# Eight pre-norms: row sums by transposed columns, or by two wide products with a matrix of ones

## The edit

The squares, added over tiles, are joined and split into an fp32r high and low part on VectorE. Two products of ones (128x128, fp32r) with these parts, 512 columns each, leave every token's sum on all partitions of a PSUM bank; they stand at the third K tile of the chunk behind the pair. ScalarE takes the root from PSUM into rstd (128x512), VectorE inverts it in place. The token sums at the pair's last K tile, the columns, the transposes and the copy go from the eight norms. The even and the odd mixer keep theirs, and the post-norms too.

```diff
@@ tiles
+        self.acc_hi, _ = at("acc_hi", [T], AC + T * 4, F32R)
+        self.acc_lo, _ = at("acc_lo", [T], SC, F32R)
+        self.ones_r, o = at("ones_r", [P], o, F32R)
@@ TensorE
+def spread_squares(pe, n, c):
+    n.skip(c.acc_ready, 5)
+    pe.wait_ge(c.ones_rounded, 1)
+    pe.wait_ge(c.acc_ready, n(c.acc_ready))
+    pe.matmul(c.m[1][:, :], c.ones_r[:, :], c.acc_hi[:, :], start=True, stop=False)
+    pe.matmul(c.m[1][:, :], c.ones_r[:, :], c.acc_lo[:, :], start=False, stop=True).then_inc(c.ssq_ready, 1)
@@ first_pair
     for k in range(KT):
-        if k == KT - 1:
-            sum_squares(pe, n, c)
         pe.wait_ge(c.h_hi_done, n(c.h_hi_done))
@@ ffn_in_tensor and nsa_tensor
     first_pair(pe, n, c, [group_slot(pe, n, c), extra_slot(n, c)])
-    chunk_products(pe, n, c, slot_after_extra(pe, n, c), c.h_hi, c.h_lo, KT, at={1: lambda: spread(pe, n, c)})
+    chunk_products(pe, n, c, slot_after_extra(pe, n, c), c.h_hi, c.h_lo, KT,
+                   at={2: lambda: spread_squares(pe, n, c)})
@@ ScalarE
+def norm_root(act, n, c):
+    n.skip(c.acc_ready, 2)
+    act.wait_ge(c.ssq_ready, n(c.ssq_ready))
+    act.activation(c.rstd[:, :], c.m[1][:, :], ACT.Sqrt, bias=c.eps, scale=1.0 / D).then_inc(c.std_ready, 1)
@@ ffn_in_scalar
     split_next(act, n, c)
     split_next(act, n, c)
-    norm_copy(act, n, c)
+    norm_root(act, n, c)
@@ nsa_scalar
     split_next(act, n, c)
-    n.skip(c.acc_ready, 2)
-    norm_std(act, n, c)
+    norm_root(act, n, c)
     act.wait_ge(c.nsa_free, n(c.nsa_free))
     act.dma_start(c.b_pos[:, :], a["pos"]).then_inc(c.pos_loaded, 16)
     act.dma_start(c.b_turn[:, :], a["b_turn"]).then_inc(c.turn_loaded, 16)
-    act.wait_ge(c.spread_ready, n(c.spread_ready))
-    act.activation(c.rstd[:, :], c.m[1][:, :], ACT.Copy).then_inc(c.rstd_copied, 1)
     split_next(act, n, c)
@@ VectorE
+def norm_inverse(dve, n, c):
+    dve.wait_ge(c.std_ready, n(c.std_ready))
+    dve.reciprocal(c.rstd[:, :], c.rstd[:, :]).then_inc(c.rstd_inverted, 1)
+    dve.wait_ge(c.rstd_inverted, n(c.rstd_inverted))
+def join_split(dve, n, c):
+    dve.wait_ge(c.acc_ready, n(c.acc_ready))
+    dve.tensor_tensor(c.acc[:, 0, :], c.acc[:, 0, :], c.acc[:, 1, :], ALU.add).then_inc(c.acc_joined, 1)
+    dve.wait_ge(c.acc_joined, n(c.acc_joined))
+    dve.tensor_copy(c.acc_hi[:, :], c.acc[:, 0, :]).then_inc(c.acc_joined, 1)
+    dve.wait_ge(c.acc_joined, n(c.acc_joined))
+    dve.tensor_tensor(c.acc_lo[:, :], c.acc[:, 0, :], c.acc_hi[:, :].bitcast(F32), ALU.subtract)\
+        .then_inc(c.acc_ready, 1)
@@ ffn_in_vector and nsa_vector
-    norm_recip(dve, n, c)
+    norm_inverse(dve, n, c)
@@ first_scalar
+    act.wait_ge(c.ones_loaded, 16)
+    act.activation(c.ones_r[:, :], c.ones[:, :], ACT.Copy).then_inc(c.ones_rounded, 1)
```

## What the kernel has to compute

```
def rms_norm(x, g):
    xf = x.astype(jnp.float32)
    return xf * lax.rsqrt(jnp.mean(xf * xf, -1, keepdims=True) + EPS) * g.astype(jnp.float32)

for layer in range(2):                       # first block
    x = x + mixer(rms_norm(x, norm_mix_g[layer]))          # even_mixer, then gla_mixer
    x = x + conv_ffn(rms_norm(x, norm_ffn_g[layer]))       # silu(conv(h @ w_gate)) * (h @ w_up) @ w_down
for l in range(2):                           # second block
    h = swiglu(rms_norm(x, ffn1_norm_pre[l]), ...)
    x = x + 0.5 * rms_norm(h, ffn1_norm_post[l])
    h = hybrid_mixer(rms_norm(x, mix_norm_pre[l]), ...)    # z = h @ w_in; compressed, selected, windowed attention
    x = x + rms_norm(h, mix_norm_post[l])
    h = swiglu(rms_norm(x, ffn2_norm_pre[l]), ...)
    x = x + 0.5 * rms_norm(h, ffn2_norm_post[l])
```

## The kernel as it stood

| what | us |
|---|---|
| measured, median of 3 (lowest to highest) | 3226.62 (3225.15 to 3226.7) |
| the profiled execution | 3221.78, span 3220.0 |
| TensorE busy | 3169.3 (98%) |
| VectorE, ScalarE, GpSimd busy | 1171.4, 1183.7, 1465.1 |
| root on columns L646, reciprocal on columns L752, copy of rstd L654 or L1935, each | 0.26, 0.18, 0.60 |
| first attention block: columns' root starts, rstd copy starts, VectorE's first take (L2082) starts | 1553.84, 1558.50, 1559.14 |
| same block: fourth chunk's first product; its w_lo ended | 1567.17; 1566.38 |
| fixed spacing of full products in a chunk | 0.227 |

### One profiled run, no edit

The page is one execution under the profiler, slowest core; times in us unless marked ns, Lnnn a source line. Parts: engine busy times, 40 slices in busy tenths (PEclk is TensorE's granted clock), DMA queues, the critical chain, the costliest instruction groups (busy, mean ns, idle before and its releaser), DMA issues.

```text
span 3220.0 us, 39171 instructions
## 1 busy us (share of the span) xinstructions
PE 3169.3 (98%) x15716; PEld 2599.8 (81%) x15716; DVE 1171.4 (36%) x1727; ACT 1183.7 (37%) x1424; POOL 1465.1 (45%) x1112
## 2 busy tenths in 40 slices
PE   8999999999999999999999999999999999999998
PEld 7878888888888888888776888888888877788887
DVE  5534431253443112211858522104221376742212
ACT  4544432444443223322428433224322243742322
POOL 4335544443544544444550454454444383154443
PEclk9999999999999999999999999999999999999999
DMA  4212222312222222222420222222222241022222
GB/s 150 79 53 105 101 94 105 109 66 79 93 103 91 105 105 91 104 92 105 145 91 14 79 92 104 92 105 92 97 98 105 79 167 69 20 87 100 96 103 93
DMA packets 46232, 302.53 MB, mean 94 GB/s; under 512 B 5392, under 2 KB 7440, under 8 KB 10784
## 3 DMA queue, kind: packets, MB, share of 16 engines
q1 hardware_dynamic: 41040, 292.79, 25.4%
q10 hardware_dynamic: 5072, 7.96, 0.8%
HBM read 296.54 MB, written 2.10 MB: 93 GB/s over the span
## 4 chain that ended last, share of the span: by engine, by line
issue 46%; POOL 35%; PE 16%; ACT 1%; DVE 1%; DMA 0%; POOLq 0%; SPq 0%; ACTq 0%; DVEq 0%
POOL w_lo L2368 35%; PE main L426 13%; PE main L1896 1%; PE main L568 1%; DMA stage<-in_w 0%; ACT b_p L2050 0%; DVE b_p L2272 0%; ACT b_pT L2042 0%; PE misc L486 0%; ACT w_hi L638 0%; DVE b_p L2247 0%; DVE y L888 0%; POOLq L97 0%; POOLq L2366 0%; PE main L527 0%
## 5 line engine op out<-in xcount | busy, mean ns | idle before, releaser
L2368 POOL TENSOR_TENSOR w_lo<-stage,w_hi 128x512 fp32r<-128x512 f32 x1104 | 1459.2, 1356 | 1720.8 <-ACT w_hi L638 1720.8
L426 PE MATMUL main<-h_hi,w_lo 128*128 128x512 f32 x2456 | 962.4, 392 | 5.3 <-POOL w_lo L2368 4.9
L426 PE MATMUL main<-h_lo,w_hi 128*128 128x512 f32 x2456 | 957.4, 390 | 0.0
L426 PE MATMUL main<-h_hi,w_hi 128*128 128x512 f32 x2456 | 957.3, 390 | 0.0
L638 ACT ACTIVATE w_hi<-stage 128x2048 fp32r<-128x2048 f32 x276 | 524.6, 1910 | 414.9 <-DMA stage<-in_w 414.1
L426 PEld LDWEIGHTS main<-h_hi,w_lo 128*128 128x128 f32 x2456 | 462.0, 188 | 108.1 <-issue 9.2
L426 PEld LDWEIGHTS main<-h_hi,w_hi 128*128 128x128 f32 x2456 | 461.9, 188 | 97.1
L426 PEld LDWEIGHTS main<-h_lo,w_hi 128*128 128x128 f32 x2456 | 462.1, 188 | 95.1 <-issue 0.5
L426 PE MATMUL main<-hid_hi,w_lo 128*128 128x512 f32 x1168 | 454.5, 389 | 0.0
L426 PE MATMUL main<-hid_hi,w_hi 128*128 128x512 f32 x1168 | 454.4, 389 | 0.0
L426 PE MATMUL main<-hid_lo,w_hi 128*128 128x512 f32 x1168 | 454.4, 389 | 0.0
(11 more groups left out here) (339 smaller groups left out, 3124.3 us busy)
## 6 DMA issues: line engine op xcount, KB each, us to landing
stage<-in_w SPq DMA_DIRECT2D x276, 1024.0 KB, 4.8
x<-in_xT SPq DMA_DIRECT2D x4, 512.0 KB, 7.5
out_x<-x ACTq DMA_DIRECT2D x4, 512.0 KB, 2.7
stage<-in_w SPq DMA_DIRECT2D x4, 256.0 KB, 7.8
b_r<-sq ACTq DMA_DIRECT2D x4, 256.0 KB, 6.8
b_r<-sq ACTq DMA_DIRECT2D x4, 255.5 KB, 8.4
ev_ws<-in_ev_ws ACTq DMA_DIRECT2D x1, 512.0 KB, 7.8
b_pos<-in_pos ACTq DMA_DIRECT2D x2, 256.0 KB, 2.7
```

What stands on the lines that cost most here:

```text
L426: last = pe.matmul(acc[:, m, :], w[a], r[b], start=start and k == 0 and j == 0, stop=stop and k == nk - 1 and j == 2)
L2368: last = e.tensor_tensor(c.w_lo[:, s, k:k + 2, :].rearrange("p k n -> p (k n)"), c.stage[:, s, k * CW:(k + 2) * CW], c.w_hi[:, s, k:k + 2, ...
```

## Forecast, written ahead of the run

TensorE, busy for 98% of the span, was taken to bound the kernel. The terms -2.7 - 0.9 + 0.3 + 8.4 summed to +5.1 us, so 3231.5 us was expected, between 3224 and 3237 us.

## Measured

Run time stayed within half a per cent, up by 0.26%.

The changed kernel took 3232.61 us (median of 14 runs, 3230.93 to 3235.06); beside it the kernel before took 3224.43 us (3222.63 to 3227.56). The ratio is 1.0026, with a 95% interval of 1.0018 to 1.0033: 8.2 us slower. The time lies in the range of 3224 to 3237 us; the change, +8.2 us, is larger than the forecast +5.1 us, and it falls in the class "slower by over 0.2%", which had been given 0.38 against 0.55 for "within 0.2%".

The account below looks back on a forecast made before the run.

Parts of the forecast that it names:

- The attention term: Two attention blocks: inverse root about 4.5 us later delays TensorE at the compression, less up to 0.9 us; +4.2 us twice, +8.4.
- strongest way to the other side: Behind the compression, where next chunks wait about 1 us for weights: slack swallows most attention delay; kernel takes about 3224 us.
- The cost of the reciprocal: On VectorE, at the norms: the 128x512 reciprocal takes about 3.3 us, instead of 0.18 us on columns.
- the third chunk behind a post-norm: Three feed-forward stages whose low weight part ends just ahead of TensorE: about 0.3 us gained in each, -0.9 us.
- The stages without a post-norm ahead: Three feed-forward norms keep the gross gain of about 0.9 us each from the removed token sums: -2.7 us.
- The transposes and the two wide products cancel: Third chunk on TensorE: removed transposes held it some 0.45 us, and the two wide products should cost the same.
- -2.7 + 0.3: Feed-forward: -2.7 us gained at three norms without a post-norm ahead; perhaps 0.3 us lost in all before the fifth chunk.
- -0.9: Term for three feed-forward stages behind a post-norm: about 0.3 us gained in each.

## Review

### Why the prediction was right in direction and range, and too small

**The main cause.** The kernel got 8.2 us slower because the inverse root comes about 5 us later into the two attention blocks, whose VectorE chain then makes TensorE wait at the compression of the keys. With only the two attention norms changed and the six feed-forward norms as before, the kernel was already 7.1 us slower (ratio 1.0024, 1.0014 to 1.0035). With only the feed-forward norms changed it was 3.3 us slower (1.0010, 1.0001 to 1.0019), of which the feed-forward stages of the profiled execution account for 1.45 us. VectorE's first take (the first finished PSUM bank times the inverse root) came 7.60 us behind the start of the third chunk (the one behind the first pair) in place of 2.63 us, and TensorE's wait at the compression went from 1.22 and 3.05 us to 5.2 us in both blocks. Asking for the sums two K tiles earlier, in all eight norms, put the kernel level with the one before (0.9994, 0.9985 to 1.0003): the attention blocks then lost 1.7 and 1.8 us in place of 4.27 and 4.41, and the two convolved feed-forward stages did better by 1.2 and 1.1 us than in the changed kernel.

**The attention term, +4.2 us for each of two blocks.** The mechanism is confirmed; the sum came out partly by luck. In the profiled executions the blocks lost 4.27 and 4.41 us. The first block lost 0.5 us at the third chunk's start and 4.3 us from there to the compression. The second lost 0.5 and only 2.5 us, since it had itself waited 3.05 us before, and 1.5 us more in one stretch at the low clock far behind the compression, which the trace of the kernel before does not have there and which also did not come with the attention norms alone changed (+2.97 us). The forecast rested on the first block, with its wait of 1.22 us. Without that stretch the two blocks lost 7.2 us, not 8.4, close to the 7.1 us of the medians with the attention norms alone changed.

**The clock.** It was not in the prediction at all. After 5.18 us of idleness the granted clock read 0.50 (1.2 GHz), and the compression's 48 products took 7.07 us instead of 5.53. Yet this 1.5 us cost nothing in the end: the kernel before waited for weights 1.04 us at the next chunk and 1.72 us within the compression of the values, the changed kernel 0 and 0.97 us, and the shift fell from +5.03 us behind the 48 products to +2.94 us at the end of the block. In the second block +8.63 fell to +7.05 us, what it had been (+7.10) ahead of the slow products. The prediction's strongest way to the other side, slack behind the compression, was thus real: it took up 2.1 and 1.6 us, but that was the clock's 1.5 us and only some 0.5 us of the first block's delay.

The Trainium skill, page "TensorE: Matmul & The Clock Gate", part on oscillation, says that a wait between bursts of products can throw the engine back to its low clock; the 5.18 us wait and the 0.50 behind it agree.

**The cost of the reciprocal.** Forecast about 3.3 us from one twice as wide, measured 3.35 us. But it isn't a term to be passed on one to one. With 64 of 512 tokens inverted in the attention norms (0.55 us in place of 3.35) the first take came 2.8 us earlier and the end of the chain 0.6 us; the kernel took 1.8 us less, which is within noise, where 8.8 at most had been expected. GpSimd's weight split moved forward too, and VectorE's operations of 128x512 with two SBUF inputs beside it took 1.67 us in place of 0.69. The Trainium skill, "GPSIMD Engine Reference", section "Specifications", states that the two engines share their SBUF interfaces and that VectorE instructions with two SBUF inputs, or in a 2-port mode, contend; the rows agree for two SBUF inputs, and the takes with one input from PSUM stayed at 1.22 us. Operations with one SBUF input were slowed too, from 0.43 to 1.40 us; no row shows in which mode they ran.

**The step that failed: the third chunk behind a post-norm.** The prediction gave the three feed-forward stages that follow a post-norm -0.3 us each, since the sums' 0.9 us would be saved and part of it lost on weights that end just ahead of TensorE. Measured +0.63, +0.59 and +0.61 us. The saving was worth nothing, as the removed sums had filled the time until the weights were there (to within 0.12 us in the first attention block), and the split of the sums lengthened that time: two more operations of VectorE (1.40 and 1.66 us) ran beside GpSimd's four, which took 6.09 us in place of 5.46. With the split left out and all products kept, the four took 5.46 us, these three stages stood at +0.02, -0.05 and +0.02 us, and the kernel was 4.7 us slower than before in place of 8.2 (the two intervals overlap; the stages show it). The prediction counted VectorE's added work only where VectorE is late, not where it slows another engine. This term was off by 3 x 0.9 = 2.7 us, and the two attention blocks had the same 0.6 us each at their third chunk.

**The stages without a post-norm ahead, -0.9 us each.** Right for one (-0.91 us), wrong for the two with a convolution: +0.25 and +0.23 us. There the later inverse root delays VectorE's gate, this ScalarE's weight rounding (259.19 us in place of 256.17 in the first such stage), and this GpSimd's low part of the fifth chunk (261.17 in place of 258.15). The changed kernel waits there, as TensorE's timeline in the first such stage shows:

```profile
267.24 0.50 PE L434 MATMUL main<-h_hi,w_lo 128*128 128x512 f32 x1 [0.85 <-POOL w_lo L2407]
```

The forecast had 0.3 us lost for both together; with the sums asked for at the first K tile the two stood at -0.95 and -0.91 us, so the loss was 1.2 and 1.1 us.

**The transposes and the two wide products cancel.** Right within 0.1 us: the stage without convolution kept -0.91 us, which is the token sums' 0.9 us alone.

**The sum.** Forecast -2.7 - 0.9 + 0.3 + 8.4 = +5.1 us. By stages of the two profiled executions: -0.43 (0.25 + 0.23 - 0.91) for the three without post-norm, +1.83 for the three behind one, +8.68 for attention, +10.1 us; a start 0.9 us earlier makes 9.2. Without the low-clock stretch of the second block the stages add to 8.6, and the medians say 8.2. The terms "-2.7 + 0.3" and "-0.9" were too hopeful by 2.0 and 2.7 us, and the attention term some 1.2 us too high.

**What stays open.** How the 5 us share out between the later place of the sums (2.7 us) and the wide reciprocal (3.2 us more) can't be told from the medians: the parts act on an elastic chain. By the traces the compression started 3.2 us sooner behind the third chunk with the sums asked first, and 0.6 us sooner with the narrow reciprocal. Why the kernel before waited 1.22 us in one block and 3.05 us in the other is known only in part: in the second GpSimd's weight splits began 2.1 us sooner and ran beside VectorE's angle steps. And the run with the sums asked first in attention alone was 3.7 us slower than the kernel before where 1.5 us had been expected; low-clock stretches of several us in some executions blur it.

### What to carry to other kernels

Work taken from the busiest engine gains nothing where it had only filled a wait: look at what ends last right behind it (here weights that ended 0.12 us before they were needed), and whether the replacement slows the engine that makes them. A vector that is inverted as 4 columns costs 0.18 us and as 512 columns 3.35 us; where a long chain hangs on its first use, ask for it as early as its inputs allow (here they were ready 1.3 us before the third chunk started). And read a wait in all its instances: one block had 1.2 us, the other 3.0. Follow a delay up to the next waits before it is added to the sum: the slow clock's 1.5 us was taken up by waits for weights that were there anyway.

### What the runs showed of the hardware that had not been expected

- The granted clock after a wait at the same place is not settled by the wait's length. The compression's 48 products took 5.53 to 5.55 us (full clock) behind waits of 1.22, 3.05 and 2.76 us, and 6.94 to 7.08 us behind five waits of 2.73 to 3.06 us and two of 4.20 and 4.30 us; behind 5.2 us always 7.06 us or more, up to 8.11 us.
- Stretches at the low clock also came inside the attention loop, with no wait ahead or one of 1.4 us, in some executions: they cost 4.8 us in one block with the attention norms put back and about 6 us in one with the sums asked first in attention alone. The executions of these two kernels lie 8 and 9 us apart, those of the changed kernel 4 us; but those of the kernel before lay up to 9 us apart too, and those with only the attention norms changed 11 us, so no run ties them to an edit.
- The reciprocal of fp32 on VectorE took 0.18, 0.55, 3.35 and 6.55 us for 4, 64, 512 and 1024 elements per partition: some 6.2 ns for each further element.
